# Six token-major value tiles computed inside the last recurrence pair, and the output stage's tiles split in another place

## The diff under test

In the last pair, 16 contraction steps of the token-major product are issued between the chain's steps (tiles 0 and 1), four more ahead of the last mean, and 28 after the last variance. ScalarE copies the results of six tiles. Their weights are loaded into `raw` and a free slot of `wr`. `vtok` takes the place of the tile `lo`. The projection stage keeps tiles 6 and 7, and applies the sigmoid to six tiles' gates at once. VectorE builds the first compression input after rotated tile 4 and not after tile 6. In the output stage `split_m` and `rest_m` of tile t+3 stand inside iteration t, where before that of tile t+2 stood at its head; the ring keeps its two slots.

```diff
+VT_TILES = 6
+VT_BANKS = (6, 7, 0, 2, 3, 5)
 # stage_recur
+        wtok_at = lambda k: flat(raw[:])[:, k * TOKW:(k + 1) * TOKW] if k < KT - 1 else m.wr[:, 2, 0:TOKW]
 # sync
             sy.wait_ge(raw_done, 6 * PAIRS)
...
+            sy.dma_start(m.wr[:, 2, 0:TOKW], g.w_tok[:, KT - 1, :]).then_inc(wtok_in, 16)
+            sy.wait_ge(factors, PAIRS)
+            sy.wait_ge(kt_set, PAIRS)
+            sy.wait_ge(rt_set, PAIRS)
+            sy.dma_start(flat(raw[:])[:, 0:(KT - 1) * TOKW], flat(g.w_tok[:, 0:KT - 1, :])).then_inc(wtok_in, 16)
 # tensor
+            def token_major(t, first, last):
+                if t == 0 and first == 0:
+                    pe.wait_ge(wtok_in, 32)
+                if t < 2 and first == 0:
+                    pe.wait_ge(bonus_set, 2 * PAIRS - 1 + t)
+                if t >= 2 and first == 0:
+                    pe.wait_ge(lane[(t - 2) // 2]["y_cent" if t % 2 else "y_out"], PAIRS)
+                for k in range(first, last):
+                    ins = nc.tensor.matmul(ps[:, VT_BANKS[t], 0:TOKW], m.hT[:, k, t * P:(t + 1) * P], wtok_at(k),
+                                           start=(k == 0), stop=(k == KT - 1))
+                if last == KT:
+                    ins.then_inc(vt_done, 1)
...
+                    if not more:
+                        token_major(c // KT, c % KT, c % KT + 1)
                     if c % LANE_C == LANE_C - 1:
                         state_outputs(p, c // LANE_C)
...
                 if more:
                     project(q, T_V, 1, 6, KT)
+                else:
+                    token_major(2, 0, KT // 2)
                 mean(p, 1)
+                if not more:
+                    pe.wait_ge(vt_out, 2)
                 gate(p, q)
             variance(PAIRS - 1, 1)
+            token_major(2, KT // 2, KT)
+            for t in range(3, VT_TILES):
+                token_major(t, 0, KT)
 # scalar
+            def copy_tokens(t):
+                act.wait_ge(vt_done, t + 1)
+                if t == 0:
+                    act.wait_ge(lo_done, 4 * PAIRS)
+                if t == TT // 2:
+                    act.wait_ge(g_done, 2 * PAIRS)
+                nc.scalar.activation(m.vtok[:, t, :], ps[:, VT_BANKS[t], 0:2 * P], ACT.Copy)
+                nc.scalar.activation(m.gates[:, t, :], ps[:, VT_BANKS[t], 2 * P:TOKW], ACT.Copy).then_inc(vt_out, 1)
...
                         y_roots(p, 0)
+                    if not more:
+                        copy_tokens(x)
...
             y_roots(PAIRS - 1, 1)
+            for t in range(2, VT_TILES):
+                copy_tokens(t)
 # stage_project
-            for t in range(TT):
-                if t >= 2:
-                    pe.wait_ge(vtok_out, t - 1)
+            for t in range(VT_TILES, TT):
+                if t >= VT_TILES + 2:
+                    pe.wait_ge(vtok_out, t - VT_TILES - 1)
...
+            nc.scalar.activation(m.gates[:, 0:VT_TILES, :], m.gates[:, 0:VT_TILES, :], ACT.Sigmoid)
+            for t in range(VT_TILES, TT):
...
-            blocks(0)
+                if t == 4:
+                    blocks(0)
             blocks(1)
 # stage_output, scalar (the vector side is changed alike, with rest_m)
             split_m(1)
+            split_m(2)
             for t in range(TT):
-                if t + 2 < TT:
-                    split_m(t + 2)
                 act.wait_ge(x2_set, t + 1)
...
                 nc.scalar.activation(ss[:, t, 1:2], ss[:, t, 0:1], ACT.Sqrt, bias=m.col[:, 3:4], scale=1.0 / D)\
                   .then_inc(rooted, 1)
+                if t + 3 < TT:
+                    split_m(t + 3)
                 for q in range(2):
                     act.wait_ge(turned, 2 * t + q + 1)
```

More of the change, by code:

```diff
@@ L267, in stage_recur @@
         spare, ksq_buf = bk[:, :, 0, :], mix[:, 2, :]
+        wtok_at = lambda k: flat(raw[:])[:, k * TOKW:(k + 1) * TOKW] if k < KT - 1 else m.wr[:, 2, 0:TOKW]
         names = lambda text: [sem(n) for n in text.split()]
+        wtok_in, vt_done, vt_out = names("wtok_in_r vt_done vt_out")
         const_in, wa_in, g_in = names("const_in_r wa_in g_in_r")
@@ L1193, in _ @@
                                              ACT.Copy).then_inc(tile_out, 1)
-            for t in range(TT):
-                act.wait_ge(vtok_done, t + 1)
+            nc.scalar.activation(m.gates[:, 0:VT_TILES, :], m.gates[:, 0:VT_TILES, :], ACT.Sigmoid)
+            for t in range(VT_TILES, TT):
+                act.wait_ge(vtok_done, t - VT_TILES + 1)
                 nc.scalar.activation(m.vtok[:, t, :], ps[:, 4 + t % 2, 0:2 * P], ACT.Copy)
@@ L1558, in stage_merge @@
         wg_lo = sb("wg_lo", [P, 2, KT * P], F32R)
-        sg = sb("sg", [P, 2, 2, HALF])
+        sg = flat(m.lo[:]).rearrange("p (h q n) -> p h q n", h=2, q=2)
         h_high, h_low, w_high, w_low = (sem(n) for n in ("h_high", "h_low", "w_high", "w_low"))
@@ L1679 @@
 X_RING = 3
+M_RING = 2
 def stage_output(nc, g, m):
@@ L1689, in stage_output @@
         wo_lo = sb("wo_lo", [P, KT, D], F32R)
-        m_hi = sb("m_hi", [P, 2, KT, P], F32R)
-        m_lo = sb("m_lo", [P, 2, KT, P], F32R)
+        m_hi = sb("m_hi", [P, M_RING, KT, P], F32R)
+        m_lo = sb("m_lo", [P, M_RING, KT, P], F32R)
         xs = sb("x_ring", [P, X_RING, D])
@@ L1752, in project @@
                     for h in range(2):
-                        nc.tensor.matmul(o(h), m_hi[:, t % 2, k, :], wo_hi[:, k, cols(h)], start=(k == 0), stop=False)
+                        nc.tensor.matmul(o(h), m_hi[:, t % M_RING, k, :], wo_hi[:, k, cols(h)], start=(k == 0), stop=False)
                     for h in range(2):
-                        nc.tensor.matmul(o(h), m_lo[:, t % 2, k, :], wo_hi[:, k, cols(h)], start=False, stop=False)
+                        nc.tensor.matmul(o(h), m_lo[:, t % M_RING, k, :], wo_hi[:, k, cols(h)], start=False, stop=False)
                     if t == 0:
@@ L1758, in project @@
                     for h in range(2):
-                        ins = nc.tensor.matmul(o(h), m_hi[:, t % 2, k, :], wo_lo[:, k, cols(h)], start=False,
+                        ins = nc.tensor.matmul(o(h), m_hi[:, t % M_RING, k, :], wo_lo[:, k, cols(h)], start=False,
                                                stop=(k == KT - 1))
@@ L1796, in split_m @@
             def split_m(t):
-                if t >= 2:
-                    act.wait_ge(summed, t - 1)
-                nc.scalar.activation(m_hi[:, t % 2, :, :], m.mT[:, :, t * P:(t + 1) * P], ACT.Copy).then_inc(m_high, 1)
+                if t >= M_RING:
+                    act.wait_ge(summed, t - M_RING + 1)
+                nc.scalar.activation(m_hi[:, t % M_RING, :, :], m.mT[:, :, t * P:(t + 1) * P], ACT.Copy).then_inc(m_high, 1)
             split_m(0)
@@ L1838, in rest_m @@
                 dve.wait_ge(m_high, t + 1)
-                if t >= 2:
-                    dve.wait_ge(summed, t - 1)
-                nc.vector.tensor_tensor(m_lo[:, t % 2, :, :], m.mT[:, :, t * P:(t + 1) * P], m_hi[:, t % 2, :, :],
+                if t >= M_RING:
+                    dve.wait_ge(summed, t - M_RING + 1)
+                nc.vector.tensor_tensor(m_lo[:, t % M_RING, :, :], m.mT[:, :, t * P:(t + 1) * P], m_hi[:, t % M_RING, :, :],
                                         ALU.subtract).then_inc(m_low, 1)
@@ L1851, in _ @@
             residual(0)
+            rest_m(2)
             for t in range(TT):
-                if t + 2 < TT:
-                    rest_m(t + 2)
                 if t + 1 < TT:
@@ L1864, in _ @@
                                                in1=gffn[:], op0=ALU.mult, op1=ALU.mult).then_inc(h2_set, 1)
+                if t + 3 < TT:
+                    rest_m(t + 3)
                 if t >= 1:
@@ L2568, in program @@
                     m.wr = sb(mixers, "wr", [P, 3, KT * P])
+                    m.lo = sb(mixers, "lo", [P, 2, S])
+                    m.vtok = flat(m.lo[:]).rearrange("p (t n) -> p t n", t=TT)
+                    m.gates = sb(mixers, "gates", [P, TT, 24])
                     with ExitStack() as ctx:
-                        m.lo = sb(ctx, "lo", [P, 2, S])
                         m.mu_lo = sb(ctx, "mu_lo", [P, 2])
@@ L2581, in program @@
                         m.qkv = sb(ctx, "qkv", [P, N_QKV, S])
-                        m.vtok = sb(ctx, "vtok", [P, TT, 2 * P])
-                        m.gates = sb(ctx, "gates", [P, TT, 24])
                         m.kcmp = sb(ctx, "kcmp", [P, N_CMP])
```

## The computation

```python
h = rms_norm(x, g_mix)
p = h @ w_in
q, kc, vc, ksl, vsl, kwn, vwn, nsa_g, p_rwkv, gate_a, gate_b = split(p)
k_c = compress(rope(kc), ...); v_c = compress(vc, ...)
o_a = nsa_mixer(rope(q), k_c, v_c, rope(ksl), vsl, rope(kwn), vwn, nsa_g)   # gates: sigmoid(nsa_g)
o_b = rwkv7_mixer(p_rwkv, ...)          # state_t = state_(t-1) * decay + rank-one updates, per head
merged = sigmoid(gate_a) * (o_a @ w_a) + sigmoid(gate_b) * (o_b @ w_b)
x = x + merged @ w_out
h2 = rms_norm(x, g_ffn)
x = x + hier_moe(h2, ...)               # router logits, then top-2 of 32 experts
out = rms_norm(x, g_final)
```

## The kernel as it stood

| what | value |
|---|---|
| median of three runs | 1868.64 us |
| the profiled execution, its own time | 1870.48 us |
| its span in the profile | 1868.6 us |
| TensorE matmul busy | 1671.2 us (89%) |
| VectorE, ScalarE, GpSimd busy | 962.1, 766.1, 373.7 us |
| granted TensorE clock, 549 to 556, 556 to 573, 573 to 585 us | 0.77, 0.50, 0.64 |
| granted TensorE clock, 585 to 592, 592 to 697, 697 to 728 us | 0.62, 1.00, 1.00 |
| TensorE idle before L1753, waiting for `m_lo`, 1150 to 1330 us | 6.6 us |
| output stage, first to last matmul | 1306.5 to 1448.5 us |

### Profiler output for the unedited kernel

One profiled execution on the slowest core, in us unless ns is written; L12 is line 12 of the kernel. 1 busy time (PEld: TensorE's weight loads), 2 busy tenths in 40 slices (PEclk: granted clock), 3 DMA queues, 4 the chain that ended last, 5 costly groups with the idle time before them and its releaser, 6 DMA issues. The chain is left out here.

```text
span 1868.6 us, 32112 instructions
## 1 busy us (share of the span) xinstructions
PE 1671.2 (89%) x13316; PEld 1182.3 (63%) x13316; DVE 962.1 (51%) x1647; ACT 766.1 (41%) x1274; POOL 373.7 (20%) x209
## 2 busy tenths in 40 slices
PE   7899999999897999799999999998998399999970
PEld 3357667666683447566666676665777377777750
DVE  2436456465443033778876111112321689999856
ACT  3324244342513001667776101101222278887752
POOL 0012112121120031000001112111000156666643
PEclk9999999999997999899999999999987599999995
DMA  3000010100002143980000311100332589999957
GB/s 148 18 35 2 2 38 2 38 2 2 26 3 96 34 116 99 310 265 2 2 1 24 124 45 47 43 34 22 115 130 93 197 299 366 370 377 373 367 195 281
DMA packets 46333, 221.63 MB, mean 119 GB/s; under 512 B 11140, under 2 KB 17668, under 8 KB 35460
## 3 DMA queue, kind: packets, MB, share of 16 engines
q1 hardware_dynamic: 34676, 194.49, 29.1%
q0 software_dynamic: 11520, 25.19, 3.8%
HBM read 201.29 MB, written 54.00 MB: 137 GB/s over the span
## 5 line engine op out<-in xcount | busy, mean ns | idle before, releaser
L330 PE MATMUL ps_recur<-hT,wr 128*128 128x512 f32 x384 | 181.9, 611 | 12.2 <-DVE bk L881 9.6
L2404 DVE TENSOR_TENSOR we_lo<-w,we_hi 128x1024 fp32r<-128x1024 f32 x128 | 178.9, 1454 | 20.6 <-ACT we_hi L2308 20.6
L1671 DVE TENSOR_TENSOR sg<-ps_merge,sg 128x1024 f32<-128x1024 f32 x16 | 19.6, 1225 | 228.7 <-ACT sg L1642 228.7
L1656 POOL TENSOR_TENSOR wg_lo<-wr,wg_hi 128x1024 fp32r<-128x1024 f32 x16 | 41.5, 2614 | 478.1 <-ACT wg_hi L1636 478.1
L2308 ACT ACTIVATE we_hi<-w 128x1024 fp32r<-128x1024 f32 x128 | 124.8, 1050 | 27.9 <-PEq L100 23.9
L330 PEld LDWEIGHTS ps_recur<-hT,wr 128*128 128x128 f32 x384 | 69.2, 193 | 83.4 <-issue 82.5
L1140 PE MATMUL ps_proj<-hT,wr 128*128 128x512 f32 x256 | 112.5, 602 | 7.9 <-ACTq L1182 7.9
L1642 ACT ACTIVATE sg<-ps_merge 128x1024 f32<-128x1024 f32 x16 | 16.4, 1023 | 246.1 <-PE ps_merge L1614 246.1
L808 POOL TENSOR_TENSOR moff<-mt,lvl 128x512 f32<-128x512 f32 x40 | 57.8, 1465 | 273.6 <-ACT mt L682 171.6
L2172 POOL TENSOR_TENSOR wd_lo<-w,wd_hi 128x1024 fp32r<-128x1024 f32 x32 | 87.1, 2722 | 112.6 <-ACT wd_hi L2323 112.6
L1435 ACT ACTIVATE prob<-prob,nmin 128x640 f32<-128x640 f32 (+7 forms) x128 | 93.1, 732 | 6.8 <-DVE nmin L1490 5.4
(11 more groups left out here) (341 smaller groups left out, 3514.1 us busy)
## 6 DMA issues: line engine op xcount, KB each, us to landing
w<-in_w SPq DMA_DIRECT2D x32, 2048.0 KB, 13.5
w<-in_w SPq DMA_DIRECT2D x32, 1024.0 KB, 12.4
y_rows<-in_zeros SPq DMA_DIRECT2D x47, 512.0 KB, 23.8
wr<-in_w_tiles SPq DMA_DIRECT2D x8, 1024.0 KB, 4.7
wr<-in_w_tiles SPq DMA_DIRECT2D x4, 1536.0 KB, 6.6
hT<-in_xT SPq DMA_DIRECT2D x8, 512.0 KB, 7.1
wr<-in_w_tiles SPq DMA_DIRECT2D x8, 512.0 KB, 3.5
wab<-in_w_ab SPq DMA_DIRECT2D x8, 512.0 KB, 3.6
```

Source lines behind the costliest of these rows:

```text
L330: ins = nc.tensor.matmul(ps[:, 6 + h, :], m.wr[:, t, k * P:(k + 1) * P], m.hT[:, k, half(h)], start=(k == 0), stop=(k == KT - 1))
L2404: v.tensor_tensor(both(w_lo[ring][:]), both(raw_unit(s, u)), both(w_hi[ring][:]), ALU.subtract)\
```

## Timing with the edit

New time over old: 0.983, so faster.

The changed kernel takes 1838.32 us (median of 4 runs, 1833.56 to 1838.88), beside 1869.29 us (4 runs, 1867.83 to 1869.99) for the kernel before. The ratio is 0.983, with a 95% interval of 0.9812 to 0.9848.

A forecast was written before the change was run, and what follows sets the result against it. It took TensorE to set the pace in two stretches, with waits around them: 1868.6 us less 17 for the moved token-major work and 7 for the output stage gives 1844.6. Predicted 1845 us, range 1839 to 1853.

The forecast's parts named there:

- Most of 9 us of waits should go; I count 7: Output stage: of 15.7 us TensorE waits for a tile's low part, 6.6 stay; 7 of the other 9 go.
- 16 of the steps fit into the chain nearly free: Last pair's chain: TensorE idles about half of each 0.81 us step, so 0.47 us token-major steps fit; 2 to 3 us less.
- Projection starts near 590.4: Projection start: 590.4 us instead of 585.6, after 28 bare steps, but at full clock at once, giving back 2 us.
- bare tail: End of the last pair, before projection: 28 token-major steps with nothing to hide behind, 13.3 us, 8 absorbed by old idle time.
- Compression can't start there, blocks are ready near 710.8: Compression start: TensorE arrives at 707.8 us but waits for key blocks, as tile 4's rotation shifts 2.8 us later.
- The step is worth 17 us: Moved token-major work, up to compression: gain of 17 us, not 20, because the key blocks are ready only near 710.8 us.
- The forecast of a slower kernel: Chain steps each 0.47 us longer, bare tail 27 us at half clock, rotation delays compression: about 1873 us; slower: 0.03.

## Review

### Why the range missed by a little

The forecast added 17 us for the moved token-major work and 7 us for the output stage. The measured sizes are 12.2 and 16.7 us. Both directions were right, both terms were mis-sized, and the larger error is in the output stage. The two errors, 9.7 us too little there and 4.8 us too much in the other term, offset each other by half, which is luck; and without the 2.6 us behind the output stage, which belong to no part of the change, the time would lie inside the range.

- **Main cause of the outcome.** About half of the 31.0 us comes from splitting the output stage's next tile ahead of the copies of the transposes, for which ScalarE had to wait until TensorE was through with the tile in hand. With that reordering alone the kernel takes 1853.83 us, 15.0 us less than before, and the stage 125.3 us instead of 142.0. With the moved token-major work alone it takes 1859.15 us, 9.6 us less. The two add up to 24.6 us by these medians, 6.4 less than the whole change. In the traces it is 11.2 + 15.9 = 27.1 of 31.5 us: with the moved work alone the output stage took 144.1 us and not 142.0, since its clock stayed low longer, and another 2.1 us lie behind the output stage. Why the medians lie further apart is open.
- **"Most of 9 us of waits should go; I count 7": the step that failed.** The waits did go, all five (one of 3.0 and four of 1.5 us, 9.1 us together, where 7 were counted). But the forecast priced a wait at its own length. In the kernel before, every one of them was followed by about 3 us of matmuls at 1.2 instead of 2.4 GHz: the granted clock of a tile was 0.90, and is 1.00 now. Filling the old waits with useless matmuls, with nothing else changed, took the stage from 142.0 to 134.9 us and the kernel from 1868.78 to 1862.82. So the clock was worth 7.1 us and the waits 9.6. The 0.90 was there to be read in the trace of the kernel before; the forecast put this cost at nothing.
- **"16 of the steps fit into the chain nearly free": right, and a little better.** The pitch stayed at 0.81 us. The forecast put the chain at 17 us instead of 19.3; from its first matmul to the end of the last it took 15.3 (550.58 to 565.84), since the clock stayed at 1.00 where it had been 0.77 and 0.50. The forecast took half of the old chain to be at half clock. In the trace it is 16.0 of the 19.3 us, from the step at 552.79 us on:

```profile
551.97 0.43 PE L519 MATMUL ps_recur<-state,an 128*128 128x64 f32 x2 [0.38 <-DVE state L966]
552.79 0.69 PE L519 MATMUL ps_recur<-state,an 128*128 128x64 f32 x2 [0.38 <-DVE state L966]
```

- **"Projection starts near 590.4": 588.5, in a trace that ran 1.0 us late.** The forecast's own terms (585.6, plus a bare tail of 13.3, less 8 of idle time absorbed, less the 2 to 3 us saved in the chain) give about 588.4 and not 590.4, and with them this half of the change would have been priced at 19 us. The bare tail was as long as forecast, 13.4 us at full clock, but the idle time before projection shrank only from 7.9 to 2.3 us. TensorE was through with the token-major work at 706.2 us, forecast 707.8.
- **"Compression can't start there, blocks are ready near 710.8": right mechanism, 712.4 us measured.** Tile 4's rotation ended at 706.5 us, near the forecast's 706.8. With the blocks put back behind the last rotated tile the wait grew from 6.4 to 10.8 us, so the rotation does gate. Measured from the chain's first step, compression starts 16.6 us earlier than before, so up to there the 17 us were right. The blocks took 6.0 us, and not the 3.9 that was carried over from the trace of before, as they now run beside GpSimd's product for the next rotated tile; put back, they took 3.8 us.
- **"The step is worth 17 us": what the forecast left out of this term.** Its times, TensorE through at 707.8 and blocks ready at 710.8 us, leave an idle gap of 3 us before compression, and it put the effect of that gap on the clock at nothing. The gap was 6.4 us, and the two passes behind it took 9.9 and 9.7 us instead of 7.3 and 7.4. With the gap filled by useless matmuls the first took 7.4 us again, and with the gap between the passes filled too, both took 7.3 to 7.4. In all 3.3 us were lost up to the output stage: 15.5 us at the first compression matmul became 12.2. So the 12.2 us are, but for rounding, the 16.6 us from the chain's first step on, less the 1.0 us by which this trace ran late, less these 3.3. In the trace with the moved work alone the output stage started 13.2 us earlier.
- **The same cost on both sides.** The neglected clock made one term too large and the other too small. The Trainium skill, in TensorE: Matmul & The Clock Gate, section HAM oscillation — how this bites in real kernels, describes groups of matmuls with waits between them where the clock falls in each wait and every group starts slow. The five tiles of the output stage agree: a wait and clock 0.90 in each, and 1.00 once nothing is waited for. The waits in the page's example last 3 to 5 us. Here waits of 1.5 us were enough, and the measurement decides. Not every trace agrees in the detail that a group starts slow; the last section has two that don't.
- **What stays open.** The last 2.6 us, behind the output stage, belong to no part of the change. That stretch has the same work in all eight kernels of this study and took 417.2 to 420.1 us in their traces; TensorE's and its helpers' waits for gathered rows varied there between 17.2 and 23.0 us, but the longest stretch (420.1 us, 22.3 us of waits) isn't the one with the longest waits (418.8 us, 23.0). I take it for scatter from run to run, which was not tested. One of the four runs of the change was 4.2 us below the next one.
- **The forecast of a slower kernel** needed chain steps longer by 0.47 us and a tail at half clock. Neither came.

### What to carry to other kernels

Price a TensorE wait as its length plus the matmuls behind it that run at half clock; compare the same matmul groups' pitch just behind the wait and further on, or read the granted clock of the stretch. In the output stage it was 7.1 us over five waits. Between the compression passes the same idle time cost 1.6 us in one trace and nothing in another, so such a figure is a mean and not a sure price. Work that is moved away from a stretch leaves a gap where the next limit stands: look for what becomes the releaser (here the rotation), and for the clock that the gap costs. If the gap can't be closed, leaving some of the work in it may be as good as moving it all; no run here tested that.

### What the runs showed that was not expected

- Matmuls that compute nothing made the kernel before faster: 30 of them in five waits, 6.0 us less (ratio 0.9964, 95% interval 0.9948 to 0.9981).
- The clock falls after one wait and not after another of the same size. Between the two compression passes TensorE idles 2.06 us and then 1.35, in the kernel before and in the one with the output stage's part alone, whose code there is identical. In the one the second pass took 7.4 us, in the other 9.0:

```profile
739.44 7.38 PE L1161 MATMUL ps_proj<-blk,cw 128*128 128x126 f32 x64 [1.35 <-DVE blk L1248]
```

```profile
740.61 9.01 PE L1161 MATMUL ps_proj<-blk,cw 128*128 128x126 f32 x64 [1.36 <-DVE blk L1248]
```

- Nor does it always fall at once, or for as long. With the moved token-major work alone, the matmuls behind a wait of 1.51 us in the output stage ran at full clock for 1 us and at half clock after that:

```profile
1367.50 0.70 PE L1803 MATMUL ps_out<-wo_hi,m_hi 128*128 128x512 f32 x2 [1.51 <-DVE m_lo L1891]
1368.04 0.62 PE L1805 MATMUL ps_out<-wo_hi,m_lo 128*128 128x512 f32 x2
1368.50 0.88 PE L1809 MATMUL ps_out<-wo_lo,m_hi 128*128 128x512 f32 x2
1369.17 1.06 PE L1803 MATMUL ps_out<-wo_hi,m_hi 128*128 128x512 f32 x2
```

  Behind the wait of 3.03 us half clock lasted 6 us in that trace and 3 in that of the kernel before. With useless matmuls in the waits, 1.66 us of this wait stayed behind six of them, and the clock did not fall at all:

```profile
1345.58 0.70 PE L1756 MATMUL ps_out<-wo_hi,m_hi 128*128 128x512 f32 x2 [1.66 <-DVE m_lo L1844]
```

- VectorE is slower beside GpSimd. The sum on rotated tiles took 3.25 us where GpSimd worked at the same time and 1.22 us where it didn't, and the sixteen block instructions 6.0 against 3.8 us. GpSimd and VectorE in the kernel after:

```profile
703.01 2.41 POOL L1275 TENSOR_TENSOR angle<-swap,sin_t 128x1024 f32<-128x1024 f32 x1 [2.01 <-DMA swap<-qkv]
...
706.65 2.34 POOL L1275 TENSOR_TENSOR turns<-swap,sin_t 128x1024 f32<-128x1024 f32 x1 [1.23 <-DVE qkv L1305]
```

```profile
703.25 3.25 DVE L1305 TENSOR_TENSOR qkv<-qkv,turns 128x1024 f32<-128x1024 f32 x1
706.43 5.97 DVE L1297 TENSOR_SCALAR blk<-paired,pe_t 128x126 f32<-128x126 f32 x16
...
713.57 1.22 DVE L1305 TENSOR_TENSOR qkv<-qkv,angle 128x1024 f32<-128x1024 f32 x1
```

The blocks grew by 2.1 us, about the 2.3 us of the GpSimd instruction beside them.
